# Loading the first x tile and weight blocks in pieces, taking the row norms from x in row layout, and computing the first values ahead of the first query

### What is the reference?

```python
h = rms_norm(x, norm_mix_g)          # x * rsqrt(mean(x*x, axis=-1) + 1e-6) * g
proj = h @ w_in                      # diff q, k, v; stick-breaking q, k, v; two gates
y_diff = differential_attention(dq, dk, dv, ...)   # 4 heads, 2 softmax maps each
y_sb = stick_breaking_attention(sq, sk, sv)
x = x + (gate_0 * (y_diff @ w_branch_diff) + gate_1 * (y_sb @ w_branch_sb)) @ w_out
h = rms_norm(x, norm_ffn_g)
x = x + (gelu(conv(h @ up_a)) * (h @ up_b)) @ w_ffn_down
return rms_norm(x, norm_final_g)
```

### What does the change do?

- The first x tile is loaded in two halves of 512 rows, and of the first two weight blocks the first 4 of 8 column groups come first; the rest of both comes after x tiles 1 and 2. All of it stays on the one queue.
- x is loaded a second time in row layout (`x_rows`, 8 tiles of 512 KB), between the transposed tiles. ScalarE squares each with its accumulated sum, which gives the row sums directly, one per partition. VectorE's additions of squares and both sums on TensorE are gone.
- ScalarE takes logarithm and exponential of the 128 x 8 sums. VectorE spreads the result over eight diagonal matrices, and TensorE multiplies them by ones (`rows_rstd`), so that the scale stands along the rows in all partitions.
- The first two key blocks are now taken in turn for each tile, and wait for the low parts only ahead of the products that use them. The low weights are used ahead of the low h.
- The first values stand ahead of the first query, and write to PSUM banks 4 to 7. `rows_rstd` stands behind the first of the four parts of the first value half.
- There are 14 warm-up matmuls in place of 15.

```diff
--- before.py
+++ after.py
@@ -71,9 +71,8 @@
         s.append(slot)
 
     k_blocks("d", 0, 2)
+    v_halves("d", 0)
     one("Q", "d", 0)
-    s.append(("V", "d", 0, 0))
-    s.append(("V", "d", 0, 1))
     one("Q", "d", 1)
     k_blocks("d", 2, 3)
     one("Q", "d", 2)
...
@@ -109,7 +108,8 @@
 LAST_VALUE = SLOTS.index(("V", "s", 1, 1))
 RAW_A, RAW_B, PAIRS = 4, 12, 3
 SHARED = LAST_VALUE + 1
-WARM_UP = 15
+WARM_UP = 14
+EARLY = 4
 
 SPLIT = [n for n, s in enumerate(SLOTS) if s[0] in ("K", "V", "down")]
...
         RB = sbuf(three, "RB", [P, S])
         PR = sbuf(three, "PR", [P, 2, S])
         AT = sbuf(three, "AT", [P, KT, Q])
...
@@ -343,7 +352,7 @@
             elif s[0] == "V" and s[3] == 1:
                 for b in range(4):
                     group_of[n, b] = group_of[n - 1, b] = len(groups)
-                    groups.append(("V", s[1], s[2], b, (turn + b) % 4))
+                    groups.append(("V", s[1], s[2], b, 4 + b if s[1:3] == ("d", 0) else (turn + b) % 4))
             elif s[0] == "diff_out":
                 for c in range(2):
                     group_of[n, c] = len(groups)
...
@@ -406,8 +415,8 @@
                     steps.extend(fill.pop(0))
                 if part == 0:
                     steps.extend(los)
-                if n == 0:
-                    late.extend([group_of[n, 0], group_of[n, 1]])
+                if n == 1:
+                    late.extend(range(4))
                 elif kind == "K" and part % 2:
                     late.append(group_of[n, part // 2])
                 elif kind == "V" and SLOTS[n][3] == 1:
@@ -444,7 +453,8 @@
 
         project_to(2)
         steps.append(("scales",))
-        project_to(at["V", "d"][0] + 1)
+        project_to(at["V", "d"][0] + 1, [[("rows_rstd",)]])
+        project_to(at["V", "d"][1] + 1)
         steps.append(("bias",))
         project_to(at["K", "d"][2])
         project_to(at["K", "s"][0], [[]] + diff_pair(0))
...
@@ -571,13 +581,33 @@
 
                         sp.wait_ge(p_mm, LAST_KV)
                     sp.dma_start(raw(n), t["weights"][n]).then_inc(w_loaded(n)[0], 16)
-                x_load(0)
-                w_load(0)
+                def rows_load(k):
+                    if k >= 3:
+
+                        sp.wait_ge(s_sq, k - 2)
+                    sp.dma_start(XRW[:, k % 3, :], t["x_rows"][k]).then_inc(row_ld[k % 3], 16)
+
+                def early_load(n):
+                    sp.dma_start(raw(n)[:, 0:EARLY * P], t["weights"][n][:, 0:EARLY * P]).then_inc(e_ld[n], 16)
+
+                def rest_load(n):
+                    sp.dma_start(raw(n)[:, EARLY * P:], t["weights"][n][:, EARLY * P:]).then_inc(w_loaded(n)[0], 16)
+
+                sp.dma_start(XT[:, 0, 0:512], t["xt"][0][:, 0:512]).then_inc(x_ld[0], 16)
+                early_load(0)
+                sp.dma_start(XT[:, 0, 512:S], t["xt"][0][:, 512:S]).then_inc(x0_ld, 16)
+                early_load(1)
                 x_load(1)
-                w_load(1)
-                for k in range(2, KT):
+                x_load(2)
+                rest_load(0)
+                rest_load(1)
+                for k in range(3, KT):
                     x_load(k)
+                    rows_load(k - 3)
                 w_load(2)
+                rows_load(5)
+                rows_load(6)
+                rows_load(7)
                 w_load(3)
                 sp.dma_start(packed[:, :], t["packed"]).then_inc(c_ld, 16)
                 sp.dma_start(XO[:, :, :], t["xt"][:, :, Q0:].rearrange("k p q -> p k q")).then_inc(xo_ld, 16)
@@ -606,6 +636,17 @@
                 act.dma_start(g_mix[:, :], t["norm_mix_g"]).then_inc(g_ld, 16)
                 act.preload_act_table_set("natural_log_exp_and_others")
 
+                def h_piece(k, at):
+                    act.activation(HT[:, 0, k, at], XT[:, k, at], ACT.Copy, scale=g_mix[:, k:k + 1]).then_inc(h_hi, 1)
+
+                def early(n):
+                    act.wait_ge(e_ld[n], 16)
+                    act.activation(pair(n)[:, 0, 0:EARLY * P], raw(n)[:, 0:EARLY * P], ACT.Copy).then_inc(e_hi, 1)
+
+                def rest(n):
+                    act.wait_ge(*w_loaded(n))
+                    act.activation(pair(n)[:, 0, EARLY * P:], raw(n)[:, EARLY * P:], ACT.Copy).then_inc(e_hi, 1)
+
                 def hi(n):
                     i = SPLIT.index(n)
                     act.wait_ge(*w_loaded(n))
@@ -614,35 +655,41 @@
                     act.activation(pair(n)[:, 0, :], raw(n), ACT.Copy).then_inc(w_hi, 1)
 
                 act.wait_ge(g_ld, 16)
-                for k in range(KT):
+                act.wait_ge(x_ld[0], 16)
+                h_piece(0, slice(0, 512))
+                early(0)
+                act.wait_ge(x0_ld, 16)
+                h_piece(0, slice(512, S))
+                early(1)
+                def rows(k):
+                    act.wait_ge(row_ld[k % 3], 16 * (k // 3 + 1))
+                    act.activation(XRW[:, k % 3, :], XRW[:, k % 3, :], ACT.Square,
+                                   accum_out=xsq[:, k:k + 1]).then_inc(s_sq, 1)
+
+                for k in range(1, KT):
                     act.wait_ge(x_ld[k], 16)
-                    act.activation(HT[:, 0, k, :], XT[:, k, :], ACT.Copy, scale=g_mix[:, k:k + 1]).then_inc(h_hi, 1)
-                    if k < 2:
-                        hi(k)
-                    if k >= 3:
-
-                        act.wait_ge(s_acc, k - 2)
-                    if k == 0:
-                        act.activation(acc[:, :], XT[:, k, :], ACT.Square).then_inc(s_sq, 1)
-                    else:
-                        act.activation(SQX[:, k % 2, :], XT[:, k, :], ACT.Square).then_inc(s_sq, 1)
+                    h_piece(k, slice(0, S))
+                    if k == 2:
+                        rest(0)
+                        rest(1)
+                    if k >= 4:
+                        rows(k - 4)
                 hi(SPLIT[2])
+                for k in range(4, KT):
+                    rows(k)
                 act.wait_ge(s_tri, 1)
                 act.activation(suffix[:, :], tri[:, :], ACT.Copy).then_inc(s_tri, 1)
                 act.activation(prefix[:, :], tri[:, :], ACT.Copy, scale=-1.0, bias=1.0).then_inc(s_tri, 1)
 
-                act.wait_ge(s_bc, 1)
-                act.activation(RB[:, :], two_banks(4), ACT.Ln, bias=eps[:, 0:1], scale=1.0 / D).then_inc(s_rt, 1)
-                act.wait_ge(s_rt, 1)
-                act.activation(RB[:, :], RB[:, :], ACT.Exp, scale=-0.5).then_inc(s_rb, 1)
-                act.wait_ge(s_rb, 1)
-                act.activation(RBQ[:, :], RB[:, Q0:S], ACT.Copy).then_inc(s_rb, 1)
-
                 def scales():
-                    act.wait_ge(s_sum, 1)
-                    act.activation(rr[:, 0, :], bank(7, KT), ACT.Ln, bias=eps[:, 0:1], scale=1.0 / D).then_inc(s_rt, 1)
-                    act.wait_ge(s_rt, 2)
+                    act.wait_ge(s_sq, KT)
+                    act.activation(rr[:, 0, :], xsq[:, :], ACT.Ln, bias=eps[:, 0:1], scale=1.0 / D).then_inc(s_rt, 1)
+                    act.wait_ge(s_rt, 1)
                     act.activation(rr[:, 1, :], rr[:, 0, :], ACT.Exp, scale=-0.5).then_inc(s_rr, 1)
+                    act.wait_ge(s_bc, 1)
+                    act.activation(RB[:, :], two_banks(6), ACT.Copy).then_inc(s_rb, 1)
+                    act.wait_ge(s_rb, 1)
+                    act.activation(RBQ[:, :], RB[:, Q0:S], ACT.Copy).then_inc(s_rb, 1)
                     act.wait_ge(s_lam, 2)
                     act.activation(lam_e[:, :], lam_s[:, :], ACT.Exp).then_inc(s_lame, 1)
 
@@ -801,40 +848,50 @@
                 run = {"ev": ev, "score": score, "turn": turn_, "av": av, "subln": subln, "sb": sb, "scales": scales,
                        "y_last": y_last, "sigmoid": sigmoid, "norm_x": norm_x, "norm2": norm2,
                        "conv": conv, "gelu": gelu, "final": final, "hi": hi}
-                for step in steps[PAIRS:]:
+                for step in [x for x in steps if x[0] != "hi" or SPLIT.index(x[1]) > 2]:
                     if step[0] in run:
                         run[step[0]](*step[1:])
 
             @block.vector
             def _(dve):
+                def h_piece(k, at, count):
+                    dve.wait_ge(h_hi, count)
+                    dve.scalar_tensor_tensor(HT[:, 1, k, at], XT[:, k, at], g_mix[:, k:k + 1],
+                                             HT[:, 0, k, at].bitcast(f32), ALU.mult, ALU.subtract).then_inc(h_lo, 1)
+
+                def early(n, at, count):
+                    dve.wait_ge(e_hi, count)
+                    dve.tensor_tensor(pair(n)[:, 1, at], raw(n)[:, at], pair(n)[:, 0, at].bitcast(f32),
+                                      ALU.subtract).then_inc(e_lo, 1)
+
                 def lo(n):
-                    dve.wait_ge(w_hi, SPLIT.index(n) + 1)
+                    dve.wait_ge(w_hi, SPLIT.index(n) - 1)
                     dve.tensor_tensor(pair(n)[:, 1, :], raw(n), pair(n)[:, 0, :].bitcast(f32),
```

(109 more changed lines are left out.)

### What does the profiler show before the change?

How to read it: one execution, slowest core, us unless ns; L and a number is a source line. 1 busy time by engine, 2 the same in 40 slices (tenths; PEclk the granted TensorE clock), 3 DMA queues, 4 the chain that set the end, 5 groups by cost and what they waited for, 6 DMA issues and landing times.

```text
span 482.0 us, 8001 instructions; the slowest of 8 cores (476.7 to 482.0 us)
## 1 busy us (share of the span) xinstructions
PE 468.5 (97%) x3170; PEld 432.0 (90%) x3170; DVE 232.7 (48%) x553; ACT 182.7 (38%) x375; POOL 15.5 (3%) x26
## 2 busy tenths in 40 slices
PE   5999999999999999999999999999999999999994
PEld 5879997879997879998899999999999999999993
DVE  2955311465311353314676476673413765555554
ACT  4934130233122222244545464442137434344443
POOL 1060000000000000200000000000000000000001
PEclk9787888878888889999999999999999999999998
DMA  7960302203110110011222009997898899999501
GB/s 215 336 195 0 133 1 88 79 10 132 44 45 0 45 44 1 2 41 48 88 59 118 0 10 334 305 345 237 268 286 308 287 304 302 337 312 321 198 1 44
DMA packets 21044, 71.34 MB, mean 148 GB/s; under 512 B 2376, under 2 KB 3820, under 8 KB 21008
## 3 DMA queue, kind: packets, MB, share of 16 engines
q1 hardware_dynamic: 20864, 70.84, 44.6%
q10 hardware_dynamic: 144, 0.00, 0.0%
HBM read 70.31 MB, written 0.52 MB: 147 GB/s over the span
## 4 chain that ended last, share of the span: by engine, by line
PE 94%; DMA 3%; DVE 1%; ACT 1%; issue 0%; DVEq 0%; ACTq 0%
PE PS L1235 20%; PE PS L1219 14%; PE PS L1260 9%; PE PS L1435 8%; PE PS L1448 8%; PE PS L1469 6%; PE PS L1186 6%; PE PS L1299 4%; PE PS L1414 3%; PE PS L1384 3%; PE PS L1372 2%; PE PS L1330 2%; PE PS L1355 2%; PE PS L1399 1%; PE PS L1250 1%; DMA g_mix<-in_norm_mix_g 1%
## 5 line engine op out<-in xcount | busy, mean ns | idle before, releaser
L1235 PE MATMUL PS<-WA,HT 128*128 128x256 f32 x768 | 103.6, 298 | 0.0
L1235 PEld LDWEIGHTS PS<-WA,HT 128*128 128x128 f32 x768 | 99.6, 207 | 2.0 <-issue 1.6
L1219 PE MATMUL PS<-HT,WA 128*128 128x512 f32 x288 | 77.6, 428 | 0.0
L1219 PEld LDWEIGHTS PS<-HT,WA 128*128 128x128 f32 x288 | 59.9, 212 | 12.7 <-issue 0.8
L812 DVE TENSOR_TENSOR WA<-RA,WA 128x1024 fp32r<-128x1024 f32 x22 | 26.8, 1218 | 22.3 <-ACT WA L614 22.2
L614 ACT ACTIVATE WA<-RA 128x1024 fp32r<-128x1024 f32 x22 | 23.2, 1055 | 34.1 <-DMA RA<-in_weights 14.6
L1469 PE MATMUL PS<-WA,GH 128*128 128x512 f32 x132 | 35.7, 408 | 0.0
L1260 PEld LDWEIGHTS PS<-HQ,RA 128*128 128x128 f32 x256 | 32.2, 201 | 0.7
L1186 PE MATMUL PS<-HT,WA 128*128 128x512 f32 x96 | 28.6, 467 | 4.3 <-DVE WA L812 4.3
L1260 PE MATMUL PS<-HQ,RA 128*128 128x130 f32 x256 | 32.5, 285 | 0.0
L913 DVE CUSTOM_DVE_ANT_1 PS<-PS,packed 128x768 f32<-128x768 f32 (+1 forms) x10 | 9.6, 965 | 46.8 <-PE PS L1299 38.6
(11 more groups left out here) (156 smaller groups left out, 668.1 us busy)
## 6 DMA issues: line engine op xcount, KB each, us to landing
RBW<-in_weights SPq DMA_DIRECT2D x72, 512.0 KB, 6.8
RA<-in_weights SPq DMA_DIRECT2D x50, 512.0 KB, 5.8
XT<-in_xt SPq DMA_DIRECT2D x8, 512.0 KB, 12.1
XO<-in_xt SPq DMA_DIRECT2D x1, 520.0 KB, 18.2
BT<-in_rel_win SPq DMA_DIRECT2D x1, 512.0 KB
GF<-in_norm_final_g SPq DMA_DIRECT2D x1, 512.0 KB, 8.3
out_y<-ZR SPq DMA_DIRECT2D x2, 256.0 KB, 2.3
packed<-in_packed SPq DMA_DIRECT2D x1, 190.0 KB, 16.5
```

The lines of the kernel that those rows point to most:

```text
L1219: last = pe.matmul(bank(groups[g][4]), w[:, i, k, :], HT[:, j, k, c * 512:(c + 1) * 512], start=k == 0 and i == j, stop=k == KT - 1 and i ...
L1235: last = pe.matmul(PS[:, groups[g][4], x * 256:(x + 1) * 256], HT[:, j, 4 * kh + k, kt * P:(kt + 1) * P], w[:, i, k, :], start=kh == 0 and ...
```

### What were the times without the change?

| what | value |
|---|---|
| time, median of 4 runs | 482.11 us (481.44 to 482.76) |
| the profiled execution | 483.75 us |
| its span, slowest core (core 6) | 482.0 us (cores 476.7 to 482.0) |
| TensorE busy | 468.5 us, 97% |
| VectorE busy | 232.7 us, 48% |
| ScalarE busy | 182.7 us, 38% |
| chain that ended last | PE 94%, DMA 3%, DVE 1%, ACT 1% |
| mean granted TensorE clock, core 6 | 0.920 |

### What was predicted before the run?

TensorE was taken to bound the start from its first key product on. From 482.1 us, 1.6 (start), 3.4 (sums) and 0.7 (clock) were taken off and 0.6 added for waiting: 477.0 us, range 474.3 to 480.2.

### What happened to the run time?

The kernel now needs 1.3% more time.

The changed kernel takes 488.6 us (median of 6 runs) beside 482.5 us for the kernel before: ratio 1.013, 95% interval 1.011 to 1.015. It is slower by 6 us, where 477.0 us was forecast.

The account below looks back on a forecast made before the run.

Parts of the forecast that it names:

- TensorE may wait up to 1 us at the new broadcast: Where TensorE multiplies the diagonals by ones: a possible wait of up to 1 us for the row scales.
- the term of + 0.6 us: In the summed time, the only addition: 0.6 us, set against the gains at the start and the sums.
- The chain: From the last row tile and the third and fourth weight blocks to the diagonals: called tight, no length given.
- The start: At the first key product: begins near 8.8 us, 2.6 us sooner, worth about 1.6 us at the later clock.
- the term of 0.7 us: Before the first key product: less idle time may shorten the slow stretch, up to 2 us, of which 0.7 counted.
- That x would stay ahead of TensorE: During the key products: x tiles expected to arrive before TensorE needs them, at about 3.3 us per tile.
- The sums: At the sums by key and six products behind them: 2.18 + 1.25 = 3.4 us gained, if the clock holds.
- The other side: First 50 us: 4 MB more delay loads, short waits, clock at 0.50, costing 6 us: 483.5 us; slower given 0.05.

### Why was the prediction wrong?

**The main cause of the 6 us.** TensorE stands still in front of the new broadcast of the row scales, for 5.0 to 7.5 us on the eight cores of the changed kernel, and runs at half clock for several microseconds behind it (0.50 from 44 to 50 us on the slowest core). The scales need all eight row tiles of the second load of x. With the old sums from the transposed tiles put back, and all else of the change left in, the kernel took 465.9 us beside 471.7 us for a form of the changed kernel that only loads one weight block earlier and still waits 5.8 us; with only a quarter of each row tile loaded it took 466.5 us. The kernel before took 463.7 us on that chip. So on that chip 5.8 us of that form's loss of 8.0 us go with the second load of x and the broadcast that waits for it. The other 2.2 us stay with the rest of the change. The changed kernel itself was not run on that chip.

**The step that failed: "TensorE may wait up to 1 us at the new broadcast".** This is the term of + 0.6 us in the sum; it came as 5.6 us of waiting, with 1.85 us ahead of the values and two stretches at half clock beside it. The chain was called tight, and its length was not counted out. On the slowest core the third weight block lands at 32.7 us; ScalarE squares the fifth row tile only behind it, at 33.67 us; that frees the buffer which the last row tile waits for, and before which the load queue has stood since 30.4 us; the tile is issued at 34.83 us and lands at 39.15 us and the fourth weight block, queued behind it, at 41.58 us; the diagonals are done at 45.03 us. TensorE had been ready since 39.46 us. From 34 to 36 us the DMA engines were 5% busy, at 20 GB/s, with 1 MB still to be loaded. The prediction named the 4 MB, but neither the time at which the last of them lands nor the in-order queue that waits for one of three buffers. Both count: with three quarters of those bytes gone the broadcast came at 38 to 40 us in place of 43 to 46, and TensorE still waited 2.7 to 5.5 us, with the DMA engines at rest from 30 to 32 us on the slowest core. Moving the fourth weight block ahead of the last row tiles did not shorten the wait (5.8 us on the slowest core), as the row tile itself was as late.

**The start came sooner than forecast, in part by luck, and no gain was left of it.** The first key product was forecast near 8.8 us and came at 6.42 us, 5 us sooner than before instead of 2.6. Of these, 2.0 us come from the pieces: the product follows the first piece of h by 1.84 us, where it took 3.83 us. The other 3.0 us come from the load of g, which the change leaves alone: it had landed by 4.6 us on the slowest core instead of 7.6, and it landed by 3.6 to 6.0 us over the cores of the changed kernel and 4.5 to 7.9 us over those of the kernel before. The slow stretch at the start did shrink, as the term of 0.7 us assumed: 0.50 for about 3.4 us (12.8 to 16.2 us) instead of about 6.8 us (9.7 to 16.5 us). That x would stay ahead of TensorE did not hold fully: waits for parts of h add up to 0.9 to 3.6 us over the cores. The key products were done at 33.2 us, where 18 of 96 were still to do before. But the values behind them were not ready: 1.85 us of waiting for the third weight block, then the 5.6 us. On the chip with full clock no gain is seen even without the second load: the run with the old sums began its key products at 6 to 9 us and was 0.45% slower than the kernel before. In its trace TensorE waits 0.4 to 0.6 us each for several parts of h, 1.4 us for the scales ahead of the second part of the values, 1.5 us for the first query and 2.0 us for the halo sum of the first scores, with the clock at 0.50 behind the last of them from about 92 to 99 us. The query stands behind the values now and its split is read soon after. How much of the last 2 us of the loss is due to that order, and how much the kernel before waits at the same places at full clock, was not measured and stays open.

**The sums.** The 2.18 us of sums by key and the slow products behind them did go. In their place the broadcast takes 3.78 us instead of 2.27, since it now falls into a stretch at half clock. The half clock that the change was to take away at 40 to 45 us came back at 43.5 to 50 us. Its price was seen within one run that had extra matmuls ahead of the wait: a core whose clock stayed up went from the broadcast to the query in 21.7 us, one whose clock fell took 24.6 us.

**The clock later on was taken as given.** The prediction carried each microsecond of the front through to the end. On the four cores that set the metric there is a stretch at 0.81 that lasts about 164 us, as on the cores of the kernel before, but it begins at 52.8 us on the slowest core instead of 21.9. The same 24 products take 6.57 us at 0.81 and 5.85 us at full clock, so 31 us at 0.81 cost an estimated 3.4 us. The rest of the trace agrees. At the first product of probabilities and values the eight cores of the kernel before stood at 112.4 to 118.1 us, on average 2.3 us ahead of these four (115.4 to 118.8 us); from there to the end they took 363.9 to 364.8 us and the four 367.5 to 367.9 us, 3.4 us more. Together these are 5.6 us, nearly all of the loss. The front at full clock was no gain, it was paid back with the same stretch later. On the four cores of the changed kernel without that stretch the rest took 356.5 to 356.6 us. So a comparison of the two kernels at one point of time inside the front makes the change look better than it is. The two slowest cores alone mislead as well: they stood at 118.06 and 118.78 us there, since the one of the kernel before had waited 1.04 us at 99.5 us and had then run at half clock for some 3.4 us, as no other core of it did.

The Trainium skill, page "TensorE: Matmul & The Clock Gate", section "Seeing it yourself", describes a current limit that takes a whole die to 13/16 of the clock when three or more of its cores run dense matmuls, and holds it while the load lasts. The level agrees with the 0.81 here. The rest agrees only in part: in the profiled run of the changed kernel cores 2 and 3 of a die had the stretch and cores 0 and 1 of the same die did not, the stretch ended after about 164 us though the matmuls went on, and on the other chip no core had it in the profiled runs.

**The other side was named too small.** The forecast gave one in twenty to a slower kernel, and as the way to it named late loads, several short waits and a second stretch at half clock, at 483.5 us. Late loads and the half clock did come, but with one wait of over 5 us on every core in place of several short ones, at 488.6 us.

### What carries over to other kernels?

Where a scale over all of the input is needed at a fixed place of TensorE's order, count its chain out to the last operation (last load, buffer free, each engine's queue) and compare it with the time at which TensorE gets there after the change, not before it: the sooner the front runs, the longer the wait. A load that waits for a buffer holds back everything behind it on an in-order queue, so look at which load there ends the chain: putting the one with a free buffer ahead brought nothing here, as the chain ended with the load that waited. What remains is to give that load a buffer that does not hang on unrelated work (here the third weight block's high part); no run tried it. Judge a gain in the front by a point behind the clock's slow stretches, or by cores that have none.

### What did the runs show of the hardware?

- TensorE idle for 2.00 us kept its clock at 1.00, and idle for 3.89 us was at 0.50 from 46 to 50 us, two cores of one run. On two others of that run 2.99 us left it at 1.00 and 2.19 us took it to 0.50 for some 3.4 us, so the length of the wait alone does not decide. With 5.62 us idle it was at 0.50 from 44 to 50 us.
- The half clock cost 2.9 us by itself over the broadcast and the values behind it (24.6 us beside 21.7).
- At 0.81 the same 24 products took 6.57 us, at 1.00 5.85 us: 12% longer, less than the clock is lower.
- With a queue that waited for a buffer, the DMA engines were 5% busy from 34 to 36 us, and with quarter rows not at all from 30 to 32 us.
- The stretch at 0.81 lasted about 164 us in both kernels though it began 31 us later in the changed one, and in one execution two cores of each die were spared.
- The same kernel before took 482.5 us on one chip and 463.7 us on another, where the mean granted clock was about 0.99 on all cores.
